# The RG-LRU gate matmuls in four 64x64 quarters of the array, in a hybrid decoder block on eight cores

## The chip, the cores and the metric

The kernel runs on the eight cores of one Trainium2 chip. Every core runs the same program on its own batch element (8 elements of 4096 tokens), and the cores exchange nothing. The time is that of the slowest core, in microseconds (us) on the device.

## The reference

One layer, `x` of 4096 x 1024 per core:

```python
h = RMSNorm(x) * g_pre
rnn_x, rnn_gate, q, k, v, attn_gate, merge = split(h @ W_in)      # 1024,1024,1024,256,256,1024,2048
c = causal_depthwise_conv4(rnn_x)
r = sigmoid(blockdiag(w_a) c + b_a);  i = sigmoid(blockdiag(w_x) c + b_x)   # 16 blocks of 64x64 each
a = exp(-8 r softplus(-lambda));  u = sqrt(1 - a*a) * (i * c);  y[t] = a[t] y[t-1] + u[t]
br_rnn  = (y * silu(rnn_gate)) @ W_rnn_out
br_attn = (window128_sink_alibi_attention(q, k, v) * silu(attn_gate)) @ W_attn_out
merged  = sigmoid(merge + b) gates of both branches, summed
out     = x + RMSNorm(merged @ W_out) * g_post
```

The two block-diagonal products in the line of `r` and `i` are what the change is about.

## The kernel before

The 4096 tokens go in 8 chunks of 512. Channels stand on the 128 partitions for everything but attention's rows, so a product of 1024 x 1024 on a chunk is 8 output tiles, each the sum of 8 matmuls of 128 x 128 weights by 512 columns (`project`, L506). The steps of a chunk on TensorE have names, and a number behind the name is the tile:

- RX and RG (the recurrent input and gate), K, Q: one output tile each. V and AG have tokens on the partitions, 16 matmuls of 256 columns (L543, L516). ML and MO make two tiles each (merge logits; the two branch outputs). O is the last product, 16 matmuls of 256 columns (L640).
- GA: the recurrence's gates of channel tile c, two matmuls (L554 for gate `a`, L556 for gate `x`). A tile of 128 channels is two blocks of 64, so the 128 x 128 weights are half zeros.
- S: scores of one group of four heads, four matmuls on 64 partitions each, two on the lower and two on the upper half of the rows (L568). T and YT are transposes, on TensorE in chunks 0 and 1 and by DMA from chunk 2 on; Ft is the same for the input. PV is the product with V (16 matmuls of 64 columns, L599).

Every engine walks a list of such steps written out by hand: one list for the first chunks, one that is repeated for each chunk, and one for the end (`FIRST_TENSOR`, `TENSOR`, `LAST_TENSOR`, and the same for SYNC, SCALAR, VECTOR, GPSIMD). `S15-` in a list belongs to the chunk before, `Ft0+` to the next one. Within an engine nothing overtakes; between engines semaphores order the work.

The weights don't fit beside the data. They are cut into 38 pieces of 512 KB and pass through a ring of 7 slots (`wring`). In the first chunk GpSimd loads each piece from the float32 input (step C) and SyncE writes it back as bfloat16 to scratch (KS). After that SyncE reloads pieces from scratch (step W, L412), 266 times; the n-th W in the list is the n-th reload in the order in which TensorE uses the pieces. W waits until TensorE has finished with what was in the slot. The same SyncE list holds the loads of x (LX, LR), the stores (ST) and the DMA transposes T (L448), YT (L437) and Ft (L427), and SyncE stands still at the first of them whose wait isn't met.

The output tiles of TensorE take the 8 PSUM banks in turn; a tile waits for its bank to be read. For the gates the path is: ScalarE copies RX out, GpSimd and VectorE make the convolution in `cacc` (CV), ScalarE casts it to `cvb` (CB, L725), TensorE multiplies (GA), ScalarE takes tanh twice and exp (GA, L734 to L740), VectorE and GpSimd go on to the scan (GA, RS, RY). `GA` of TensorE with its wait for the gate weights `wga` and `wgx`, `ring_tiles`, CB of ScalarE, and the loads behind C3 on GpSimd (L1019, L1020) are the code that the change touches beside the lists.

Of the kernel before, what the change touches and what calls it, by code (L numbers as in the profile page):

```python
# [1175 lines left out]
```

## Time and profile before

| | |
|---|---|
| median of three timed runs | 1250.03 us (1247.2 to 1250.44) |
| profiled execution: span of the slowest core (core 2) | 1245.6 us |
| the median less that span | 4.4 us |
| spans of the eight cores | 1229.0 to 1245.6 us |
| TensorE busy, share of the span | 94% |
| VectorE, ScalarE, GpSimd busy | 78%, 67%, 35% |
| mean DMA rate | 206 GB/s |

The span reaches from the first to the last instruction of one core. The profile gives no time for the profiled execution from outside; what the timed runs have beyond a span is launch and end. A busy time counts an instruction from its start to its modelled end. As matmuls overlap, a matmul of 512 columns is shown with some 380 ns though the next starts after 216 ns. Where the time goes on TensorE is therefore read from the starts.

### The profile page before, as it was taken

How to read it: one execution, taken by the hardware profiler on the slowest of the kernel's cores; microseconds unless marked ns; L12 is line 12 of the kernel's file. 1: busy time of each engine (PE TensorE's matmuls, PEld its weight loads, DVE VectorE, ACT ScalarE, POOL GpSimd, SP SyncE). 2: the span in 40 equal slices, each digit the busy share in tenths (PEclk: the TensorE clock that was granted, in tenths of full speed). 3: DMA queues.
4: the chain of work that ended last, by engine and by line, in shares of the span. 5: the costliest groups of instructions: out<-in, count | busy, mean ns of one | idle time of the engine just before them, and what ended most of it. 6: DMA issues, size and time to landing. Idle time of an engine off the chain costs nothing.

```text
span 1245.6 us, 31902 instructions; the slowest of 8 cores (1229.0 to 1245.6 us)
## 1 busy us (share of the span) xinstructions
PE 1175.8 (94%) x7819; PEld 666.3 (53%) x7936; DVE 974.9 (78%) x2512; ACT 835.8 (67%) x2012; POOL 439.7 (35%) x622
## 2 busy tenths in 40 slices
...
GB/s 222 202 210 194 229 210 246 185 221 178 216 137 225 221 155 231 234 211 237 158 170 242 225 223 213 157 225 236 185 238 207 199 254 155 242 240 155 182 222 147
DMA packets 167218, 256.55 MB, mean 206 GB/s; under 512 B 110848, under 2 KB 110976, under 8 KB 167040
## 3 DMA queue, kind: packets, MB, share of 16 engines
...
q14 instruction: 107, 0.88, 0.3%
...
## 4 chain that ended last, share of the span: by engine, by line
PE 74%; DMA 10%; issue 6%; SPq 4%; ACT 3%; DVE 2%; POOL 1%; ACTq 0%; DVEq 0%; POOLq 0%
PE bk L506 55%; PE bk L516 7%; DMA PT<-probs 3%; DMA wring<-scr 3%; PE bk L640 3%; PE bk L568 2%; PE bk L599 2%; PE bk L543 2%; DMA wgx<-wG 1%; ACT probs L799 1%; SPq L427 1%; PE bk L556 1%; PE bk L554 1%; DMA wring<-wP 1%; DMA xres<-x 1%
## 5 line engine op out<-in xcount | busy, mean ns | idle before, releaser
L506 PE MATMUL bk<-hT,wring 128*128 128x512 bf16 x2592 | 594.0, 383 | 24.9 <-DMA wring<-scr 12.0
L506 PEld LDWEIGHTS bk<-hT,wring 128*128 128x128 bf16 x2688 | 258.8, 98 | 328.6 <-issue 39.8
L799 ACT ACTIVATE probs<-SC,nm 128x129 bf16<-128x129 f32 x512 | 205.2, 403 | 68.7 <-DVE nm L931 25.7
L1083 POOL TENSOR_TENSOR mrg<-Mt 128x512 bf16<-128x512 f32 x64 | 84.4, 1321 | 248.6 <-DVE Mt L983 248.2
L931 DVE CUSTOM_DVE_ANT_0 SC<-bk,dmask_sb,dc 128x128 f32<-128x128 f32 x512 | 149.4, 349 | 0.6 <-DVE bk L927 0.2
L869 DVE SCALAR_TENSOR_TENSOR cacc<-xr,pv,cacc 128x512 f32<-128x512 f32 x192 | 136.1, 777 | 9.0 <-POOL xr L1039 5.8
L983 DVE SCALAR_TENSOR_TENSOR Mt<-Mt,bk 128x512 f32<-128x512 f32 x128 | 85.8, 684 | 65.9 <-PE bk L506 57.6
L506 PE MATMUL bk<-yga,wring 128*128 128x512 bf16 x511 | 120.9, 379 | 3.8 <-DVE nm L931 2.1
L815 ACT ACTIVATE Mt<-bk,dc 128x512 f32<-128x512 f32 x128 | 81.7, 682 | 61.0 <-PE bk L506 33.4
L506 PE MATMUL bk<-ygr,wring 128*128 128x512 bf16 x499 | 118.6, 379 | 1.2 <-ACT xr L719 0.5
L927 DVE COPY_PREDICATED bk<-selm,bk 128x256 f32<-128x256 uint8 x256 | 96.9, 424 | 28.0 <-ACT probs L799 15.2
L516 PE MATMUL bk<-wring,hT 128*128 128x256 bf16 x1024 | 117.9, 273 | 0.5 <-DVE TG L881 0.5
L640 PE MATMUL bk<-wring,mrg 128*128 128x256 bf16 x1024 | 115.7, 273 | 2.3 <-POOL mrg L1083 1.6
L1061 POOL TENSOR_TENSOR Wt<-Wt,e 128x512 f32<-128x512 f32 x64 | 90.9, 1441 | 53.9 <-ACT e L745 53.9
L640 PEld LDWEIGHTS bk<-wring,mrg 128*128 128x128 bf16 x1024 | 99.2, 98 | 16.4 <-issue 3.4
L516 PEld LDWEIGHTS bk<-wring,hT 128*128 128x128 bf16 x1024 | 99.2, 98 | 15.7 <-issue 1.1
L1056 POOL TENSOR_TENSOR e<-At 128x512 f32<-128x512 f32 x64 | 66.8, 1049 | 101.5 <-ACT At L740 101.3
L799 ACT ACTIVATION_READ_ACCUMULATOR probs<-SC,nm 128x1 f32 x512 | 96.3, 188 | 0.0
L1049 POOL TENSOR_SCALAR cacc<-xr,pv 128x512 f32<-128x512 f32 x64 | 55.9, 876 | 85.3 <-DVE Wt L876 65.0
L506 PEld LDWEIGHTS bk<-yga,wring 128*128 128x128 bf16 x512 | 49.9, 98 | 64.8 <-issue 5.7
L881 DVE SCALAR_TENSOR_TENSOR TG<-TG,bk 128x512 f32<-128x512 f32 x64 | 43.6, 685 | 47.2 <-ACT TG L751 47.0
L506 PEld LDWEIGHTS bk<-ygr,wring 128*128 128x128 bf16 x512 | 49.1, 98 | 58.3 <-issue 1.3
...
## 6 DMA issues: line engine op xcount, KB each, us to landing
wring<-scr SPq DMA_DIRECT2D x266, 512.0 KB, 6.9
wring<-wP POOLq DMA_DIRECT2D x38, 512.0 KB, 11.0
scr<-wring SPq DMA_DIRECT2D x38, 512.0 KB, 10.3
xres<-x SPq DMA_DIRECT2D x32, 512.0 KB, 7.8
out<-xres SPq DMA_DIRECT2D x32, 512.0 KB, 5.4
xt<-x SPq DMA_DIRECT2D x28, 512.0 KB, 7.9
PT<-probs SPq DMA_TRANSPOSE x96, 4.7
yga<-yg SPq DMA_TRANSPOSE x48, 5.4
```

The source lines that it names most:

```text
L506: ins = e.matmul(bank(key)[:], lhsT=ws[:, d, j * 128:(j + 1) * 128], rhs=rhs[:, d, :], start=(d == 0), stop=(d == 7))
L516: ins = e.matmul(bank(("AG", ch, i))[:, k * 256:(k + 1) * 256], lhsT=hT[ch % 2][:, d, t0:t0 + 128], rhs=ws[:, d, :], start=(d == 0), stop= ...
L640: ins = e.matmul(bank(("O", ch, k))[:, j * 256:(j + 1) * 256], lhsT=mrg[:, m, tt * 128:(tt + 1) * 128], rhs=ws[:, m, :], start=(m == 0), s ...
L799: e.activation(out=P(H)[:, k * w:k * w + 129], in_=SC[s][:, k, :], func=AF.Exp, scale=-1.0, bias=nm[s][:, k:k + 1], accum_out=den[U % 2][: ...
L815: e.activation(out=M(n, k), in_=bank(("ml", ch, 2 * i + k))[:], func=AF.Tanh, scale=0.5, bias=dc[:, DC_HBG + k * 8 + i:DC_HBG + k * 8 + i ...
L869: e.scalar_tensor_tensor(out=cacc[n % 2][:], in0=xr[n % 2][:, k:k + TC], scalar=pv[:, PV_CW + c * 4 + k:PV_CW + c * 4 + k + 1], in1=cacc[n ...
L927: e.copy_predicated(out=sc[:, :, 0, :], mask=selm[:], data=sc[:, :, 1, :]).then_inc(S["sel"], 1)
L931: e.tensor_tensor_reduce(out=SC[s][:, k, 0:128], in0=bank(("s", ch, i, k // 2))[:, k % 2 * 256:k % 2 * 256 + 128], in1=msk, scale=-SLOPES[ ...
L983: e.scalar_tensor_tensor(out=M(n, k), in0=M(n, k), scalar=1.0, in1=bank(("mo", ch, 2 * i + k))[:], op0=ALU.add, op1=ALU.mult).then_inc(fre ...
L1056: e.tensor_tensor(out=e2[:, n % 2, :], in0=A(n), in1=A(n), op=ALU.mult).then_inc(S["e2"], 1)
L1061: e.tensor_tensor(out=W(n), in0=W(n), in1=e2[:, n % 2, :], op=ALU.mult).then_inc(S["u"], 1)
L1083: e.tensor_tensor(out=mrg[:, i, :], in0=M(n, 0), in1=M(n, 1), op=ALU.add).then_inc(S["mrg"], 1)
```

## The change

The 64 steps GA on TensorE become 32 steps GP, each for two channel tiles c0 (even) and c1 (odd). For each of the two gates GP issues four matmuls of 64 rows by 64 columns of weights on 512 data columns: tile c0's blocks stand at (rows 0-63, output 0-63) and (64-127, 64-127), tile c1's blocks at (64-127, 0-63) and (0-63, 64-127). So the four quarters of the array hold four blocks. For that, CB writes the odd tiles with their halves exchanged, in two instructions on 64 partitions in place of one on 128. The gate weights lose their zeros and come with one load of half the size. The four tiles of GP take four banks in turn, and GP waits for both casts. All fifteen lists are written anew, in SyncE's as many steps as before; the pieces are reloaded 266 times as before.

```diff
@@ ring_tiles @@
-    if ph == "GA":
-        return [("ga", ch, i), ("gx", ch, i)]
+    if ph == "GP":
+        return [(g, ch, c) for g in ("ga", "gx") for c in (2 * i, 2 * i + 1)]
@@ build_program @@
-    wG = inp("wG", [2, 128, 8, 128])
+    wG = inp("wG", [128, 8, 128])
-    wga = sb("wga", [128, 8, 128], BF16)
-    wgx = sb("wgx", [128, 8, 128], BF16)
+    wg = sb("wg", [128, 8, 128], BF16)
@@ block.tensor @@
-            def GA(ch, c):
-                n = ch * 8 + c
-                if n == 0:
-                    e.wait_ge(S["ld_wga"], 16)
-                    e.wait_ge(S["ld_wgx"], 16)
-                e.wait_ge(S["cvb"], n + 1)
-                wait_room(e, ("ga", ch, c))
-                e.matmul(bank(("ga", ch, c))[:], lhsT=wga[:, c, :], rhs=cvb[n % 2][:], start=True, stop=True).then_inc(S["tiles"], 1)
-                wait_room(e, ("gx", ch, c))
-                e.matmul(bank(("gx", ch, c))[:], lhsT=wgx[:, c, :], rhs=cvb[n % 2][:], start=True, stop=True).then_inc(S["tiles"], 1)
+            def GP(ch, i):
+                c0, c1 = 2 * i, 2 * i + 1
+                if ch == 0 and i == 0:
+                    e.wait_ge(S["ld_wg"], 16)
+                e.wait_ge(S["cvb"], ch * 8 + c1 + 1)
+                lo, hi = slice(0, 64), slice(64, 128)
+                for g, w0 in (("ga", 0), ("gx", 64)):
+                    ws = slice(w0, w0 + 64)
+                    wait_room(e, (g, ch, c0))
+                    for r in (lo, hi):
+                        ins = e.matmul(bank((g, ch, c0))[r, :], lhsT=wg[r, c0, ws], rhs=cvb[0][r, :], start=True, stop=True)
+                    ins.then_inc(S["tiles"], 1)
+                    wait_room(e, (g, ch, c1))
+                    for r, q in ((hi, lo), (lo, hi)):
+                        ins = e.matmul(bank((g, ch, c1))[q, :], lhsT=wg[r, c1, ws], rhs=cvb[1][r, :], start=True, stop=True)
+                    ins.then_inc(S["tiles"], 1)
@@ block.scalar, CB @@
-                    e.activation(out=cvb[n % 2][:], in_=cacc[n % 2][:], func=AF.Identity).then_inc(S["cvb"], 1)
+                    if i % 2:
+                        e.activation(out=cvb[1][0:64, :], in_=cacc[1][64:128, :], func=AF.Identity)
+                        e.activation(out=cvb[1][64:128, :], in_=cacc[1][0:64, :], func=AF.Identity).then_inc(S["cvb"], 1)
+                    else:
+                        e.activation(out=cvb[0][:], in_=cacc[0][:], func=AF.Identity).then_inc(S["cvb"], 1)
@@ block.gpsimd, C @@
                     if i == 3:
-                        e.dma_start(out=wga[:], in_=wG[0]).then_inc(S["ld_wga"], 16)
-                        e.dma_start(out=wgx[:], in_=wG[1]).then_inc(S["ld_wgx"], 16)
+                        e.dma_start(out=wg[:], in_=wG).then_inc(S["ld_wg"], 16)
@@ _layouts @@
-    wG = np.zeros((2, 128, 8, 128), f)
+    wG = np.zeros((128, 8, 128), f)
     for i, wg in enumerate((w_rg_a[0], w_rg_x[0])):
         for c in range(8):
-            wG[i, 0:64, c, 0:64] = wg[2 * c]
-            wG[i, 64:128, c, 64:128] = wg[2 * c + 1]
+            for half in range(2):
+                r = half if c % 2 == 0 else 1 - half
+                wG[r * 64:r * 64 + 64, c, i * 64:i * 64 + 64] = wg[2 * c + half]
```

The lists, cut to the stretches that the prediction speaks of (SYNC and TENSOR in full):

```diff
@@ FIRST_SYNC @@
-    LD3 LX0 LD2 LX1 LD0 LX2 LX3 LX0+ LX1+ KS0 KS1 KS2 KS3 KS4 KS5 LX2+ LX3+ KS6 KS7 KS8 W0 KS9 KS10 KS11 KS12 W0 KS13 KS14 W0 KS15
...
+    LD0 LD2 LD3 LX0 LX1 LX2 LX3 LX0+ LX1+ LX2+ KS0 KS1 KS2 KS3 KS4 KS5 LX3+ KS6 W0 KS7 KS8 KS9 KS10 KS11 KS12 KS13 W0 W0 KS14
...
@@ SYNC @@
-    W0 T14- W0 W0 LX0+ W0 YT5- W0 W0 W0 T15- T0 YT6- W0 T1 LX1+ T2 W0 YT7- W0 W0 W0 W0 W0 W0 ST3--- LX2+ W0 W0 T3 W0 T4 W0 YT0 T5
-    ST0-- ST1-- W0 W0 T6 T7 W0 YT1 W0 W0 W0 W0 W0 W0 T8 W0 W0 Ft0+ LX3+ W0 W0 ST2-- T9 Ft1+ YT2 W0 T10 LR3-- W0 LR0- W0 T11 LR1-
-    T12 YT3 Ft2+ T13 Ft3+ LR2- YT4 W0 W0 W0
+    W0 W0 W0 W0 W0 LX0+ LX1+ W0 T14- T15- YT5- YT6- ST3--- W0 W0 W0 T0 W0 W0 YT7- W0 W0 T1 T2 W0 W0 W0 W0 W0 W0 T3 ST0-- ST1--
+    W0 W0 W0 T4 T5 W0 T6 T7 W0 LR3-- LR0- LX2+ LX3+ W0 W0 W0 W0 T8 YT0 YT1 T9 Ft0+ LR1- W0 W0 YT2 Ft1+ W0 W0 W0 W0 ST2-- T10
+    LR2- T11 W0 T12 T13 Ft2+ W0 W0 Ft3+ YT3 YT4 W0
@@ FIRST_TENSOR @@
-    Ft0 Ft1 Ft2 Ft3 RX0 RX1 K0 Q0 Q1 GA0 Q2 Q3 GA1 K1 V0 S0 S1 S2 V1 T0 Ft0+ Ft1+ T1 S3 S4 RX2 RX3 S5 S6 T2 S7 AG0 AG1 T3 AG2 T4
-    T5 RG0 RG1 PV0 Q4 PV1 Q5 Q6 Q7 YT0 YT1 AG3 RX4 GA2 GA3 Ft2+ S8 S9 PV2 Ft3+ RX5 T6 T7 RG2 RG3 PV3 S10 S11 T8 T9 AG4 AG5 AG6 AG7
...
+    Ft0 Ft1 Ft2 Ft3 RX0 RX1 K0 Q0 Q1 Q2 Q3 S0 S1 S2 GP0 RX2 V0 RX3 T0 S3 V1 K1 Ft0+ T1 S4 S5 S6 T2 AG0 AG1 T3 S7 Ft1+ T4 AG2 PV0
+    AG3 Q4 RG0 RG1 T5 Q5 RX4 GP1 PV1 RX5 Q6 S8 Q7 S9 S10 T6 T7 RG2 Ft2+ RG3 Ft3+ YT0 PV2 Q0+ Q1+ S11 YT1 YT2 T8 T9 PV3 S12 T10
...
@@ TENSOR @@
-    S14- RG5- O0-- O1-- O2-- O3-- YT4- O4-- O5-- T13- PV5- O6-- O7-- Q0 Q1 Q2 RX0 T14- RX1 K0 GA6- RG6- RG7- GA7- PV6- Q3 S15- S0
-    ML1- T15- S1 S2 K1 V0 YT5- PV7- YT6- RX2 AG0 V1 T0 YT7- AG1 Ft0+ RX3 YT0 AG2 YT1 AG3 RG0 YT2 RG1 GA0 GA1 T1 T2 MO0- S3 S4 S5
-    Q4 Q5 T3 T4 RX4 Q6 RX5 ML2- Q7 MO1- MO2- GA2 PV0 S6 S7 GA3 ML3- YT3 ML4- PV1 T5 MO3- S8 S9 S10 RG2 RG3 PV2 MO4- MO5- RX6 Ft1+
-    RX7 ML5- ML6- PV3 GA4 GA5 ML7- MO6- T6 MO7- S11 S12 S13 ML0 RG4 AG4 T7 T8 PV4 Ft2+ Ft3+ T9 AG5 T10 T11 T12 AG6 AG7
+    S14- YT4- RG5- T13- O0-- O1-- O2-- O3-- O4-- O5-- O6-- PV5- O7-- RX0 RX1 Q0 Q1 Q2 K0 GP3- S15- RG6- RG7- S0 Q3 YT5- K1 ML1-
+    T14- T15- PV6- Ft0+ V0 S1 S2 PV7- AG0 AG1 AG2 V1 YT6- YT7- AG3 Ft1+ T0 T1 RG0 T2 RX2 RX3 RG1 T3 T4 GP0 S3 T5 MO0- S4 Q4 ML2-
+    MO1- RX4 RX5 Q5 Q6 Q7 MO2- T6 T7 T8 GP1 PV0 ML3- S5 S6 S7 ML4- PV1 MO3- ML5- MO4- S8 S9 S10 RG2 RG3 YT0 YT1 YT2 MO5- RX6 PV2
+    ML6- ML7- RX7 S11 GP2 MO6- T9 T10 ML0 MO7- S12 S13 AG4 AG5 PV3 Ft2+ Ft3+ AG6 RG4 YT3 T11 AG7 T12 PV4
@@ SCALAR @@
-    O2-- RG5- O3-- RS2- O4-- O5-- O6-- S14- O7-- Q0 Q1 CB6- CB7- RX0 Q2 RX1 K0 GA6- RG6- Fq0+ RG7- GA7- Q3 S15- S0 ML1- RS3- K1
-    YT5- V0 S1 S2 Ft0+ RX2 YT6- YT7- AG0 CB0 AG1 AG2 CB1 RX3 AG3 V1 RG0 RG1 GA0 GA1 Fq1+ Q4 S3 Q5 Q6 RS0 ML2- CB2 CB3 YT0 S4 YT1
...
+    RG5- O2-- O3-- RS2- O4-- O5-- S14- O6-- RX0 RX1 O7-- CB6- Q0 CB7- Q1 Q2 K0 GA6- GA7- RG6- RG7- S15- Q3 S0 YT5- K1 ML1- Fq0+
+    RS3- V0 AG0 S1 AG1 AG2 Fq1+ CB0 YT6- YT7- S2 RG0 CB1 AG3 RX2 RX3 V1 RG1 YT0 GA0 GA1 S3 S4 YT1 YT2 YT3 Q4 RS0 ML2- Ft0+ Ft1+
...
@@ VECTOR @@
-    O0-- OB3--- O1-- O2-- RG5- SG5- OB0-- PV5- O3-- O4-- T13- O5-- OB1-- O6-- O7-- CV3- RY2- T14- SG6- RG6- PV6- RG7- GA6- S15- S0
-    GA7- S1 T15- T0 SG7- S2 PV7- CV0 AG0 RY3- AG1 AG2 RG0 RG1 AG3 Fh0+ MO0- GA0 GA1 S3 S4 S5 CV1 T1 T2 T3 RY0 MO1- SG0 MO2- PV0
...
+    SG5- O0-- O1-- OB3--- RG5- T13- OB0-- O2-- O3-- O4-- CV3- O5-- OB1-- PV5- O6-- O7-- RY2- S15- GA6- GA7- SG6- RG6- RG7- S0
+    CV0 T14- T15- SG7- PV6- PV7- S1 S2 AG0 RY3- AG1 AG2 AG3 RG0 RG1 Fh0+ T0 S3 GA0 T1 GA1 S4 MO0- CV1 MO1- SG0 RY0 MO2- GA2 PV0
...
@@ FIRST_GPSIMD @@
-    Fq0 C0 C1 Fq1 Fq2 Fq3 Fq0+ C2 C3 CV0 RX0 RX1 C4 CV1 C5 C6 Fq1+ C7 C8 C9 C10 VP0 GA0 GA1 CV2 CV3 RX2 RX3 C11 RS0 Fq2+ Fq3+ C12
...
+    Fq0 C0 C1 Fq1 Fq2 Fq3 C2 C3 C4 C5 CV0 Fq0+ C6 RX0 RX1 CV1 C7 RX2 C8 Fq1+ C9 CV2 CV3 Fq2+ GA0 GA1 VP0 C10 C11 C12 RX3 RS0
...
```

## Rows read from the trace of the kernel before

**Rows 1.** The page: head, busy share and instructions of each engine.

```profile
span 1245.6 us, 31902 instructions; the slowest of 8 cores (1229.0 to 1245.6 us)
PE 1175.8 (94%) x7819; PEld 666.3 (53%) x7936; DVE 974.9 (78%) x2512; ACT 835.8 (67%) x2012; POOL 439.7 (35%) x622
```

**Rows 2.** Windows, core 2: us, busy per engine, granted clock, DMA share, GB/s.

```profile
30.00:40.00 10.00, 3.21 (x13) 1.29 (x12) 4.69 (x6) 3.08 (x6) 2.38 (x5) 0.76 1.05 197
576.00:723.00 147.00, 143.08 (x948) 81.04 (x962) 120.21 (x309) 103.27 (x249) 51.49 (x73) 1.00 0.77 210
```

**Rows 3.** TensorE's waits, core 2: total us, times, longest.

```profile
PE bk L652 <- DVE hb L855: 15.7, 4, 10.8
PE bk L506 <- DMA wring<-scr: 12.0, 6, 3.2
PE bk L554 <- DMA wgx<-wG: 6.8, 1, 6.8
```

**Rows 4.** The same wait on core 1, core 3 and core 6.

```profile
PE bk L506 <- DMA wring<-scr: 6.6, 4, 2.4
...
PE bk L506 <- DMA wring<-scr: 7.8, 5, 2.6
...
PE bk L506 <- DMA wring<-scr: 3.9, 4, 1.4
```

**Rows 5.** Timeline of TensorE: start us, us, line, form, count [idle before].

```profile
599.21 0.38 PE L506 MATMUL bk<-hT,wring 128*128 128x512 bf16 x1
599.52 0.61 PE L568 MATMUL bk<-kbuf,qT 64*128 64x256 bf16 x8
600.07 1.90 PE L506 MATMUL bk<-hT,wring 128*128 128x512 bf16 x8
...
726.17 10.30 PE L506 MATMUL bk<-hT,wring 128*128 128x512 bf16 x47 [2.60 <-DMA wring<-scr]
736.32 0.38 PE L554 MATMUL bk<-cvb,wga 128*128 128x512 bf16 x1
736.53 0.38 PE L556 MATMUL bk<-cvb,wgx 128*128 128x512 bf16 x1
...
760.22 3.66 PE L516 MATMUL bk<-wring,hT 128*128 128x256 bf16 x32
```

**Rows 6.** Weight loads of TensorE, one PV step's first two, and a group's mean.

```profile
604.32 0.10 PEld L599 LDWEIGHTS bk<-vdif,PT 128*128 128x128 bf16 x1 [0.89 <-issue]
604.35 0.10 PEld L599 LDWEIGHTS bk<-vbuf,PT 128*128 128x128 bf16 x1
...
L554 PEld LDWEIGHTS bk<-cvb,wga 128*128 128x128 bf16 x64 | 6.3, 98 | 14.6 <-issue 8.8
```

**Rows 7.** Groups by line, ScalarE's cast.

```profile
L725 ACT ACTIVATE cvb<-cacc 128x512 bf16<-128x512 f32 x64 | 38.9, 628 | 41.3 <-DVE cacc L869 41.2
```

**Rows 8.** Chain and queue at the start: start us, us, what.

```profile
21.55 16.99 DMA wgx<-wG
39.93 4.53 PE bk L506 x16
...
wga<-wG POOLq DMA_DIRECT2D x1, 256.0 KB, 15.7
```

**Rows 9.** SyncE's queue at the chunk boundary.

```profile
714.10 1.19 SPq L448 DMA_TRANSPOSE PT<-probs  x1
715.43 1.23 SPq L427 DMA_TRANSPOSE hT<-hb  x1
716.77 0.53 SPq L406 DMA_DIRECT2D xres<-x  x1
717.45 1.19 SPq L437 DMA_TRANSPOSE yga<-yg  x1
718.79 3.45 SPq L412 DMA_DIRECT2D wring<-scr  x4
```

**Rows 10.** DMA issues: count, KB each, median us to landing; minimum, median, maximum of L412.

```profile
wring<-scr SPq DMA_DIRECT2D x266, 512.0 KB, 6.9
PT<-probs SPq DMA_TRANSPOSE x96, 4.7
...
DMA to landing us min/median/max: 3.1/6.9/15.2
```

More of the change, by code:

```diff
@@ L76 @@
+    W0 W0 T15 W0 YT4 W0 YT5 ST0- W0 YT6 W0 YT7 W0 W0 W0 LR3- LR0 W0 W0 W0 W0 W0 ST1- ST2- ST3- W0 W0 W0 LR1 W0 LR2 W0 LR3 W0 ST0
+    ST1 ST2 ST3
 """.split()
 FIRST_TENSOR = """
-    Ft0 Ft1 Ft2 Ft3 RX0 RX1 K0 Q0 Q1 GA0 Q2 Q3 GA1 K1 V0 S0 S1 S2 V1 T0 Ft0+ Ft1+ T1 S3 S4 RX2 RX3 S5 S6 T2 S7 AG0 AG1 T3 AG2 T4
-    T5 RG0 RG1 PV0 Q4 PV1 Q5 Q6 Q7 YT0 YT1 AG3 RX4 GA2 GA3 Ft2+ S8 S9 PV2 Ft3+ RX5 T6 T7 RG2 RG3 PV3 S10 S11 T8 T9 AG4 AG5 AG6 AG7
-    T10 YT2 YT3 Q0+ Q1+ Q2+ Q3+ S12 S13 S14 PV4 RX6 T11 RX7 ML0 ML1 GA4 PV5 YT4 S15 RG4 GA5 Q4+ RG5 AG0+ T12 T13 AG1+ Q5+ RX0+
@@ new lines @@
+    AG3 Q4 RG0 RG1 T5 Q5 RX4 GP1 PV1 RX5 Q6 S8 Q7 S9 S10 T6 T7 RG2 Ft2+ RG3 Ft3+ YT0 PV2 Q0+ Q1+ S11 YT1 YT2 T8 T9 PV3 S12 T10
+    AG4 AG5 AG6 Q2+ GP2 AG7 RX6 RX7 T11 S13 PV4 ML0 S14 S15 T12 YT3 Q3+ ML1 T13 YT4 T14 RG4 RG5 PV5 K0+ K1+ AG0+ T15 PV6 Q4+ Q5+
+    S0+ GP3 RX0+ RX1+ YT5 AG1+ YT6 PV7 AG2+ AG3+ YT7 RG6 V0+ RG7 V1+ RX2+ S1+ RX3+ Q6+ S2+ S3+ S4+ Q7+ RG0+ RG1+ T0+ T1+ MO0 S5+
+    GP0+ MO1 PV0+ ML2 T2+ T3+ T4+ MO2 PV1+ S6+ S7+ RX4+ RX5+ YT0+ T5+ MO3 ML3 ML4 MO4 GP1+ S8+ PV2+ RG2+ T6+ RG3+ AG4+ S9+ T7+
@@ L99 @@
-    O0- RG4 RG5 PV4 O1- O2- PV5 O3- GA6 GA7 ML0 O4- O5- PV6 O6- O7- RG6 RG7 ML1 PV7 ML2 ML3 MO0 MO1 MO2 ML4 MO3 MO4 ML5 ML6 ML7
-    MO5 MO6 MO7 O0 O1 O2 O3 O4 O5 O6 O7
+    S14- O0-- RG5- O1-- O2-- PV5- O3-- S15- O4-- O5-- O6-- ML1- RX0 Q0 Q1 O7-- RX1 GP3- Q2 Q3 K0 K1 RX2 RX3 PV6- S0 S1 RG6- RG7-
+    Q4 Q5 RG0 Q6 Q7 GP0 S2 RG1 V0 PV7- V1 S3 YT4- AG0 AG1 RX4 AG2 AG3 RX5 MO0- GP1 RG2 RG3 S4 ML2- PV0 S5 S6 ML3- PV1 MO1- MO2-
+    MO3- S7 S8 S9 ML4- RX6 ML5- MO4- MO5- PV2 GP2 S10 ML6- RX7 S11 S12 S13 ML7- PV3 MO6- MO7- S14 S15 AG4 AG5 AG6 AG7 RG4 RG5
@@ L101 @@
+    O0- O1- PV4 PV5 ML0 O2- O3- GP3 O4- O5- O6- O7- RG6 PV6 ML1 PV7 RG7 ML2 ML3 MO0 MO1 MO2 MO3 ML4 MO4 ML5 MO5 MO6 ML6 ML7 MO7
+    O0 O1 O2 O3 O4 O5 O6 O7
 """.split()
 FIRST_SCALAR = """
-    Fq0 Fq1 Fq2 Fq3 Ft0 Fq0+ Ft1 Ft2 Ft3 RX0 RX1 CB0 K0 CB1 Fq1+ GA0 Q0 Q1 GA1 K1 Q2 Q3 V0 S0 V1 S1 S2 Ft0+ Ft1+ S3 RX2 RX3 S4 S5
-    AG0 AG1 AG2 S6 S7 RS0 RG0 CB2 CB3 RG1 Q4 Fq2+ Fq3+ YT0 YT1 AG3 Q5 Q6 Q7 RX4 GA2 GA3 Ft2+ S8 S9 RX5 RG2 Ft3+ RG3 AG4 S10 AG5
-    RS1 S11 YT2 AG6 Q0+ Q1+ YT3 AG7 CB4 Q2+ Q3+ S12 S13 S14 RX6 CB5 RX7 ML0 ML1 YT4 GA4 GA5 RG4 RS2 AG0+ S15 AG1+ Q4+ RG5 RX0+
```

90 lines of the change are left out of this document (44 added, 46 removed).

## The prediction, made before the changed kernel was run

> **What bounds the kernel now.** I read the page first, then windows, then TensorE's waits, then the timeline around single steps. The page [rows 1] has TensorE busy 94% of 1245.6 us, VectorE 78%, ScalarE 67%. A middle chunk [rows 2] repeats every 147 us with TensorE at 143.08 us, the full clock of 2.4 GHz granted (1.00) and the DMA engines 77% busy. So TensorE's stream sets the time, and the rest matters where TensorE waits for it. It waits [rows 3] 15.7 us for the first input, 6.8 us once for the gate weights, and 12.0 us in six places for reloaded weights. The last differs by core: 6.6, 7.8 and 3.9 us on cores 1, 3 and 6 [rows 4]; over all eight the wait of this name has a mean of 6.9. The timed median, 1250.0, is 4.4 us over the span of core 2; I work in changes of the span and add them to 1250.0.
>
> **Units of TensorE time** [rows 5]. From 726.17 on, 47 matmuls of 512 columns take 10.30 us; less the last one's 0.38 that is 9.92 over 46, or 0.216 us each. A gate matmul costs the same: 736.32 to 736.53. 32 matmuls of 256 columns take 3.66 us, 0.109 each. Two S steps together (599.52 to 600.07) take 0.55 us for eight matmuls of 256 columns, which in a row would be 0.87: the two row halves run at once, as four slots of 0.109, 0.436 us. What is left of the 0.55 is 0.11, and ahead of them 599.21 + 0.216 = 599.43 leaves another 0.09. So to enter and leave the split array costs 0.20 us, 0.10 a switch.
>
> **Gates on TensorE.** Before: 128 matmuls x 0.216 = 27.6 us. After: 32 steps GP of eight 64x64 matmuls. If the four quarters run at once, a step streams twice 0.216 us, 32 x 0.432 = 13.8 us: 13.8 gained. The trace shows two row halves at once and nothing of two column halves, so that is the point on which most hangs (first rival).
>
> **Switches.** Going through TensorE's lists chunk by chunk, leaving out T, YT and Ft of chunks 2 on (they issue nothing there), I count 60 visits of S before, 120 switches. The new lists break S up more (10 visits in TENSOR in place of 7): 80 visits of S and 32 of GP, 203 switches, as some GP stand next to S. I price 64x64 next to 64x128 as a switch too. 83 more x 0.10 = 8.3 us lost.
>
> The Trainium skill, "TensorEngine Tiling (Array Packing)", Key Properties, says that a change of the tiling mode drains TensorE; by that rule, the trace agrees, with 0.20 us in and out.
>
> **Weight loads in GP.** Each of the eight matmuls has its own. The second four can load while the first four stream. Within the first four the last quarter starts three loads late. In PV a load starts 0.03 us behind the one before, though one lasts 0.098 [rows 6]. So this is 0 (S shows nothing) to 3 x 0.098 = 0.29 us a step, 0 to 9.4 us in all. I take 3 x 0.03 = 0.09, 2.8 us, since PV's loads are the nearest rows. TensorE in sum: -13.8 + 8.3 + 2.8 = -2.7 us (-5.5 to +3.9).
>
> The same page, Gotcha 2, says that column tiling excludes the fast weight load, and "TensorE: Matmul & The Clock Gate" gives a slow load as columns / 1.2 GHz, an estimate of 0.053 us for 64 columns. With that the stagger would be 0.16 us a step and TensorE's sum about 0; nothing in this trace shows a load of 64 columns.
>
> **The casts.** 32 of 64 are now two instructions. One takes 0.628 us [rows 7], and as the free size stays 512 I price a half-height one the same: +20 us on ScalarE, 836 to 856 us of 1246. Cover is ScalarE's idle third, and in these casts it already waits 41.2 us for VectorE. Behind a cast in its queue stand copies of RX and tanh of AG, for which TensorE needs the bank. Without cover it would be up to 20 us; I take 0. GP waits for both casts and for four banks in a row. In SCALAR both casts stand six steps or more before TensorE's GP. 0, with up to 0.6 us a step if late.
>
> **The start.** TensorE stood at the first gate step until the second gate load landed (a chain piece of 16.99 us from 21.55), and the clock fell to 0.76 in that stretch [rows 2, 8]. Now Q2, Q3 and three S come before GP0, and one load replaces two. The fp32 loads run one after the other at DMA share 1.05, and wgx lands at 38.54 against 21.03 + 15.7 = 36.7 for wga: a gate load takes some 1.8 us of that stream. So at least about 1.8 us is gained even if all that follows waits for weights, at most the 6.8 us plus the slow clock after them. Next late are the pieces behind (RX2, V). I take -3, bounds 0 and -8.
>
> **The weight reload at the chunk boundary.** At 723.6 TensorE has finished O7 and waits 2.60 us for the weights of Q0 [rows 5]. SyncE shows why [rows 9]: T13, Ft3, LR2 and YT4 stand ahead, YT4 goes at 717.45 and the load at 718.79, and a load takes 6.9 us [rows 10], so it lands at 725.7. In the new SYNC the first two loads for after O7 (RX0's and Q0's) stand directly behind T13 and Ft2, ahead of Ft3, YT3 and YT4. On ScalarE S13 now precedes O0 too, which lets T13 go earlier. That can end the wait: -6.9 in the mean of the cores, -12.0 on core 2. But the loads for RG0 and RX2 have moved the other way, behind T14, T15, YT5, YT6 and ST3, where before RG0's stood with 12 us to spare. The chain from S15 on TensorE: RG6 and RG7, tanh and four exps 6.8 us; T15 4.7 [rows 10]; VectorE 1.8; YT6 and ST3 issued 1.7; load 6.9: 21.9 us. TensorE's work from S15 to RG0 (RG6 RG7 S0 Q3 K1 ML1 PV6 V0 S1 S2 PV7 AG0-2 V1 AG3, units as above) is 23.3. A margin of 1.4 us, less than the spread of a load (3.1 to 15.2). I give half of the mean back: -3.5, bounds -12 and 0.
>
> **Sum.** -2.7 - 3 - 3.5 = -9.2; 1250.0 - 9.2 = 1241 us, its own range 1232 to 1248.
>
> **Rivals.** (1) Quarters run only two at a time. For: no row shows column halves at once. Against: S shows row halves at once. GP then has four slots, 32 x 0.432 = 13.8 us more, less the stagger of 2.8, which hides: 1241 + 11 = 1252. Chance 0.17.
>
> The tiling page, Gotcha 1, says that different row tiles can't access the same bank at once; GP's two blocks of one tile do share a bank, and this would cause that rival: four slots if the queue finds the allowed pairs, and in strict order five, which by the same rows is 32 x 1.08 = 34.6 us of streaming and 1259 us. In S each row half writes its own bank, so no row here tests it.
>
> (2) Slower: the loads of RG0 and RX2 come late in each of six chunks. For: the margin of 1.4 us, the long tail of loads. Against: medians just fit. At a chain 4.4 us longer it costs 3 us a chunk, 18 us: 1259. It decides from (9.2 + 3.8) / 6 = 2.2 us a chunk. Chance 0.16.
>
> (3) TensorE gains and then waits for DMA: reloads start when slots come free, so a faster TensorE only waits longer. For: 12.0 us of such waits. Against: DMA share 0.77 in a chunk. 1248. Chance 0.12.
>
> **Numbers.** Forecast 0.55. About 0.3%, 3.8 us, is what a measurement can tell from no change, so faster is below 1246.3, slower above 1253.8. Faster: 0.50 of the forecast, 0.06 of (3), 0.04 of (1). Slower: 0.07 of (1), 0.15 of (2). The rest is the same: 0.18. Range 1230 to 1256: it takes in (1) and (3), the stagger's upper end and most of the forecast; (2), and the case that all of core 2's waits go, are mostly left out.
>
> **What would show it.** Start to start, a GP of some 0.5 us plus 0.2 of switches confirms the quarters; 0.9 or more is (1). Starts of the four matmuls 6 to 30 ns apart confirm the stagger. The wait of project (L506) for reloads should fall from 12.0 us at the first step after O7; if it appears before RG0 or RX2 instead, (2) is at work. TensorE should pass GP0 without a wait for the gate weights. I am wrong in kind if the GP stream takes four slots or the waits for reloads grow.

## The result: about 17 us faster, and the profile after

The changed kernel takes 0.9864 of the time of the kernel before, 95% interval 0.9816 to 0.9912: 17 us of 1250 (11 to 23 by the interval), so about 1233 us where the forecast was 1241. Timed again beside two of the experiments it came to 0.9886 (0.9785 to 0.9987), which is 14 us. Executions in which a die's cores get a lower clock than the others are left out of every comparison here, so that the ratio is not that of the raw medians (1259.5 and 1250.2), and one experiment below has a single time and no ratio.

The page of the changed kernel, its head, the engines and the reloads; it answers to [rows 1, 10]:

```profile
span 1230.0 us, 32273 instructions; the slowest of 8 cores (1217.2 to 1230.0 us)
PE 1180.5 (96%) x8064; PEld 657.3 (53%) x8064; DVE 982.7 (80%) x2512; ACT 861.3 (70%) x2044; POOL 464.7 (38%) x621
...
wring<-scr SPq DMA_DIRECT2D x266, 512.0 KB, 6.4
```

TensorE's busy time stands 5 us above that of [rows 1], though 13.8 us of streaming went. That comparison misleads: [rows 1] is core 2, whose trace has 7819 matmuls beside 7936 weight loads, so that 117 records are missing. Core 6 of the kernel before has all of them:

```profile
PE 1187.6 (96%) x7936; PEld 667.4 (54%) x7936; DVE 972.2 (78%) x2512; ACT 835.4 (67%) x2012; POOL 440.1 (35%) x622
```

On the same core the busy time fell by 7.1 us, to 1180.5, and on each of the eight it fell. Where the time went is read from TensorE's starts. I took three landmarks, the last matmul of O7 of chunk 0, of O7 of chunk 4, and the last matmul of all, as means over the eight cores (us), and in each stretch TensorE's idle time, counted where it was over 0.15 us at a time:

| | start to O7 of chunk 0 | four chunks, to O7 of chunk 4 | to the end | end |
|---|---|---|---|---|
| before | 274.3 (idle 31.1) | 585.9 (7.2) | 369.5 (7.2) | 1229.7 |
| after | 277.6 (34.7) | 576.9 (1.8) | 360.4 (2.2) | 1214.9 |
| difference | +3.3 (+3.6) | -9.0 (-5.4) | -9.1 (-5.0) | -14.8 |

So the start lost, and two stretches gained about 9 us each, somewhat more than half of it idle time. What is left can be split once more. While the granted clock is 0.50 (1.2 GHz in place of 2.4), half of the time in which TensorE works is lost to the clock, an estimate from the trace's clock records. The remainder is the stream of matmuls at full clock:

| after less before | start | four chunks | to the end | sum |
|---|---|---|---|---|
| idle | +3.6 | -5.4 | -5.0 | -6.8 |
| lost to the clock | +0.7 | -0.6 | -1.4 | -1.3 |
| stream | -1.1 | -2.9 | -2.7 | -6.7 |

The lengths and the idle time come from one profiled execution of each kernel; differences under some 2 us in them are not read as results below. The stream repeats better: 1178.6 us before, and 1177.9 to 1178.2 in three experiments with the same matmuls; 1171.9 after, and 1171.1 to 1172.6 in four further profiles with its matmuls.

A window of one repeated chunk, core 6 of the changed kernel (us, busy per engine, granted clock, DMA share, GB/s), against [rows 2]:

```profile
576.00:719.00 143.00, 142.95 (x975) 79.38 (x974) 119.96 (x308) 106.48 (x252) 56.85 (x72) 1.00 0.82 214
```

A chunk now repeats after 143.5 us, and in it TensorE is never idle. In the window of before it was idle for 4 of 147 us: 2.7 us in two waits, and the rest in gaps of 0.05 to 0.16 us, as 14 of that window's matmul records are missing.

TensorE's waits on core 6 (total us, times, longest), against [rows 3, 4]:

```profile
PE bk L659 <- DVE hb L866: 19.5, 5, 12.6
PE bk L647 <- DMA wring<-wP: 8.7, 3, 4.8
PE bk L575 <- ACT qT L772: 4.6, 3, 2.0
...
PE bk L507 <- DVE nm L942: 1.7, 2, 0.9
...
PE bk L647 <- DMA wring<-scr: 0.8, 1, 0.8
```

The wait for the gate weights is gone and that for reloaded weights nearly so: over the eight cores, all lines together, a mean of 7.1 us before and 0.9 after. Before, each of the eight cores waited 0.4 to 2.6 us within 3 us behind O7 of chunks 1 to 3; after, none does. New is 8.7 us in chunk 0's O for pieces that GpSimd loads (`wP`). It stands on core 6 and, with 5.3 us, on core 2 and on no other core; it is why core 6 is the slowest of this execution. It belongs to no core and not to the change alone: in a second profile of the changed kernel it stands on cores 1 and 5 (4.5 and 3.9 us), and in a kernel below whose lists of the first chunks are the old ones core 2 waits 13.6 us there.

The gate steps on TensorE's timeline, core 6 (start us, us, line, form, count), against [rows 5]:

```profile
296.70 0.38 PE L507 MATMUL bk<-hT,wring 128*128 128x512 bf16 x1
297.01 0.40 PE L558 MATMUL bk<-cvb,wg 64*64 64x512 bf16 x2
297.02 0.40 PE L562 MATMUL bk<-cvb,wg 64*64 64x512 bf16 x2
297.25 0.38 PE L558 MATMUL bk<-cvb,wg 64*64 64x512 bf16 x2
297.26 0.38 PE L562 MATMUL bk<-cvb,wg 64*64 64x512 bf16 x2
297.57 0.40 PE L575 MATMUL bk<-kbuf,qT 64*128 64x256 bf16 x4
297.90 0.82 PE L507 MATMUL bk<-hT,wring 128*128 128x512 bf16 x3
```

L558 is tile c0 and L562 tile c1. Four matmuls of 64x64 start within 0.01 us (one by one 0, 3, 6 and 10 ns), and the next four 0.24 us behind: 0.216 of streaming and 0.024 between. From the end of the slot before (296.92) to the first is 0.09, and from the end of the second four's slot (297.47) to S is 0.10. In 244 of the 256 GP steps of the eight cores the first four start within 10 ns. The four quarters run at once.

### The profile page after: what moved, and what is told of

The parts are those of the page before. It is cut to its first block, busy times and chain, and to the rows that moved or that the text cites. A ratio compares the mean times of both kernels' runs of the same rounds, so it can differ in the third digit from the quotient of the medians.

```text
span 1230.0 us, 32273 instructions; the slowest of 8 cores (1217.2 to 1230.0 us)
## 1 busy us (share of the span) xinstructions
PE 1180.5 (96%) x8064; PEld 657.3 (53%) x8064; DVE 982.7 (80%) x2512; ACT 861.3 (70%) x2044; POOL 464.7 (38%) x621
## 4 chain that ended last, share of the span: by engine, by line
PE 90%; DMA 5%; issue 1%; ACT 1%; DVE 1%; POOL 1%; SPq 0%; POOLq 0%; ACTq 0%; DVEq 0%
PE bk L507 64%; PE bk L647 9%; PE bk L517 8%; PE bk L575 3%; DMA wring<-wP 3%; PE bk L544 2%; PE bk L606 2%; PE bk L558 1%; DMA out<-xres 1%; DMA wring<-scr 1%; DMA xres<-x 1%; PE bk L586 0%; ACT hb L712 0%; ACT hT L717 0%; POOL e L1066 0%
## 5 line engine op out<-in xcount | busy, mean ns | idle before, releaser
L507 PE MATMUL bk<-hT,wring 128*128 128x512 bf16 x2688 | 607.2, 381 | 4.8 <-ACT hT L717 2.2
L880 DVE SCALAR_TENSOR_TENSOR cacc<-xr,pv,cacc 128x512 f32<-128x512 f32 x192 | 144.4, 814 | 22.9 <-POOL cacc L1059 12.6
L647 PE MATMUL bk<-wring,mrg 128*128 128x256 bf16 x1024 | 120.6, 278 | 11.2 <-DMA wring<-wP 8.7
L1066 POOL TENSOR_TENSOR e<-At 128x512 f32<-128x512 f32 x64 | 73.5, 1155 | 80.7 <-PE bk L507 50.5
L900 DVE TENSOR_TENSOR_SCAN Wt<-At,hstate,Wt 128x512 f32<-128x512 f32 x64 | 84.4, 1359 | 0.0
L836 ACT ACTIVATE junk<-bk 128x512 bf16<-128x512 f32 x64 | 37.9, 593 | 51.3 <-PE bk L647 49.6
```

The lines of the kernel that those rows point to most:

```text
L507: ins = e.matmul(bank(key)[:], lhsT=ws[:, d, j * 128:(j + 1) * 128], rhs=rhs[:, d, :], start=(d == 0), stop=(d == 7))
L647: ins = e.matmul(bank(("O", ch, k))[:, j * 256:(j + 1) * 256], lhsT=mrg[:, m, tt * 128:(tt + 1) * 128], rhs=ws[:, m, :], start=(m == 0), s ...
L880: e.scalar_tensor_tensor(out=cacc[n % 2][:], in0=xr[n % 2][:, k:k + TC], scalar=pv[:, PV_CW + c * 4 + k:PV_CW + c * 4 + k + 1], in1=cacc[n ...
L900: e.tensor_tensor_scan(out=W(n), data0=A(n), data1=W(n), initial=hstate[:, c:c + 1], op0=ALU.mult, op1=ALU.add).then_inc(S["y"], 1)
```

## The experiments

### Full gate matmuls in the new lists

Theory: the new order and the quarters each bring a part. Rival: the quarters bring all.

```diff
-                lo, hi = slice(0, 64), slice(64, 128)
-                for g, w0 in (("ga", 0), ("gx", 64)):
-                    ws = slice(w0, w0 + 64)
-                    wait_room(e, (g, ch, c0))
-                    for r in (lo, hi):
...
+                for g, w0 in (("ga", 0), ("gx", 128)):
+                    for c in (c0, c1):
+                        wait_room(e, (g, ch, c))
+                        e.matmul(bank((g, ch, c))[:], lhsT=wg[:, c, w0:w0 + 128], rhs=cvb[c % 2][:], start=True, stop=True).then_inc(S["tiles"], 1)
```

The cast is one instruction and the gate load of the old size again.

> The new lists with the gates as before inside each GP step: four matmuls of 128x128 weights (zeros included), the cast of an odd tile in one instruction, one gate load of the old total size. Theory (the gain comes from the lists, which took away TensorE's waits; the quarters only pay for the extra switches): TensorE's stream gets 32 x (0.863 - 0.651) = 6.8 us longer for the gates and about 2.5 us shorter for the 21 places where a GP stood next to an S, the gate load adds up to 2 us at the start: 4 to 6 us slower than the changed kernel, so 10 to 13 us faster than before (ratio 0.990 to 0.992). Rival (the quarters make the gain): most of the 17 us is lost, 1246 to 1250 us, ratio 0.997 to 1.000.

Measured: 0.9936 (0.9902 to 0.997), 8.0 us less than before. Its stretches are 278.5, 581.0 and 362.0, ending at 1221.5. A middle chunk takes 144.5 us where the changed kernel takes 143.4 to 143.9. So the lists bring some 8 us, and the quarters 6.6 (ends of the two profiles) to 9 (ratios). The stream is 1179.6 us here and 1171.9 in the changed kernel, 7.7 apart. The expectation had the sign of one term wrong: where a GP stands next to an S, quarters save more, not less, since they share a switch (0.98 us together, where full matmuls with S would be 0.86 + 0.22 + 0.20 = 1.28). That makes 6.8 + 21 x 0.09 = 8.7 us in all.

### The quarters in the old lists

GP stands where the gates of the odd tile stood; the even tile's place is struck out. Casts, weights and their one load are those of the changed kernel.

```diff
@@ TENSOR @@
-    RX0 T14- RX1 K0 GA6- RG6- RG7- GA7- PV6-
+    RX0 T14- RX1 K0 RG6- RG7- GP3- PV6-
...
-    YT2 RG1 GA0 GA1 T1 T2
+    YT2 RG1 GP0 T1 T2
...
-    MO2- GA2 PV0 S6 S7 GA3 ML3-
+    MO2- PV0 S6 S7 GP1 ML3-
...
```

> The old lists with the quartered gates: GP stands where the odd GA stood, the even GA of TensorE is dropped, all else of the change (casts, layout, one gate load) is in. Theory (lists make the gain): the stream is at most 6.8 us shorter, and the waits at the chunk boundary stay; 2 to 7 us faster than before (ratio 0.994 to 0.998). Rival (quarters make the gain): 12 us faster or more, ratio below 0.990.

Measured: 1.0443 (1.0344 to 1.0542), 55 us slower. Neither theory had that. A chunk takes 155 to 157 us. TensorE's waits on core 0:

```profile
PE bk L505 <- DVE nm L940: 16.9, 8, 3.2
...
PE bk L573 <- DVE TG L890: 11.5, 11, 1.1
PE bk L505 <- ACT At L743: 8.1, 8, 1.5
```

TensorE waits for banks that VectorE's minimum over the scores (`nm`), its product with the recurrent gate (`TG`) and ScalarE's tanh (`At`) still hold. GP takes four banks in a row where GA took two, and the even tile's gates, on which the recurrence waits, come later than before. The end of the profile is 54 us later than before, with the stream unchanged: 41 are idle time, and 13 are lost to the clock, which is granted at half in more stretches. So the reorder is no ornament on the quarters: in these places of the old lists they lose 55 us.

### The quarters at the even tile's place, with S13 moved

GP1 and GP3 of the repeated list stand at the even tile's place, and S13 of ScalarE ahead of O0 (an edit that is tried alone further down). The cut is against the list of the run above.

```diff
@@ TENSOR @@
-    RX0 T14- RX1 K0 RG6- RG7- GP3- PV6-
+    RX0 T14- RX1 K0 GP3- RG6- RG7- PV6-
...
-    MO2- PV0 S6 S7 GP1 ML3-
+    MO2- GP1 PV0 S6 S7 ML3-
```

> Old lists with the quartered gates once more, with two differences from the first such run: in the repeated TensorE list GP1 and GP3 stand where the even GA stood (GA2, GA6) in place of the odd one, and S13 goes ahead of O0 on ScalarE. Theory (the 4.4% of the first such run came from GP standing late, with ScalarE and what is queued on it waiting for it): chunks come back from 156 to about 144 us, and the kernel is 9 to 15 us faster than before, ratio 0.988 to 0.993. Rival (four banks taken at once, or both casts waited for, is what the old lists can't bear): chunks stay above 150 us, ratio above 1.02.

Measured: 1.0081 (1.0049 to 1.0113), 10 us slower than before and between the theory and the rival. A chunk takes 147 us. Of the 45 us between this run and the one above, S13 brings 9 where it is moved alone, so most of the loss was GP's late place, if the two edits add up. What is left is one wait, here on core 7:

```profile
PE bk L505 <- ACT At L743: 13.4, 13, 1.5
```

The mean of the cores is 16.8 us, all lines together, against 11.1 in the kernel above: TensorE comes round to a bank of the gates before ScalarE has taken its tanh.

### The first loads for after O7, later and earlier

In the changed kernel the two loads go behind Ft3, YT3 and YT4 again:

```diff
@@ SYNC @@
-    LR2- T11 W0 T12 T13 Ft2+ W0 W0 Ft3+ YT3 YT4 W0
+    LR2- T11 W0 T12 T13 Ft2+ Ft3+ YT3 YT4 W0 W0 W0
```

> The changed kernel with one edit in the repeated SyncE list: the reloads for RX0 and Q0 go behind Ft3, YT3 and YT4, as they stood before. Theory (their place ends the wait after O7): TensorE waits about 2 us again after each O7, project's wait for reloads grows to 6 to 12 us, and the kernel is 6 to 12 us slower than the changed one, ratio to before 0.992 to 0.996. Rival (it is another move in the lists, such as S13 ahead of O0 on ScalarE, that ends it): within 2 us of the changed kernel, ratio 0.985 to 0.988.

Measured: 0.9853 (0.9794 to 0.9912), no slower than the changed kernel; the waits for reloads have a mean of 1.5 us. My first theory, that the place of these loads ended the wait, fell. SyncE's queue at the end of chunk 3 in this kernel, core 7, which answers to [rows 9], and TensorE there:

```profile
696.77 2.57 SPq L449 DMA_TRANSPOSE PT<-probs  x2
699.49 2.88 SPq L428 DMA_TRANSPOSE hT<-hb  x2
702.52 3.30 SPq L438 DMA_TRANSPOSE yga<-yg  x2
705.97 0.93 SPq L413 DMA_DIRECT2D wring<-scr  x2
...
711.38 1.91 PE L647 MATMUL bk<-wring,mrg 128*128 128x256 bf16 x16
713.13 1.24 PE L507 MATMUL bk<-hT,wring 128*128 128x512 bf16 x5
```

The whole queue is early: the last two transposes of probabilities stand from 696.77, and the load goes, still behind all transposes, at 705.97, 7.2 us before TensorE needs its weights at 713.13. In [rows 9] the last of these transposes went at 714.10 only and the load at 718.79, 4.8 us before TensorE was ready for it at 723.57.

The reverse in the kernel before:

```diff
@@ SYNC @@
-    T12 YT3 Ft2+ T13 Ft3+ LR2- YT4 W0 W0 W0
+    T12 YT3 Ft2+ T13 W0 W0 Ft3+ LR2- YT4 W0
```

> The kernel before with one edit in the repeated SyncE list: the reloads for Q0 and Q1 go directly behind T13, ahead of Ft3, LR2 and YT4. Theory: the wait after O7 falls from about 2 us a chunk to near 0, 5 to 9 us faster than before, ratio 0.993 to 0.996. Rival (T13 itself comes too late, as S13 stands behind O0 on ScalarE): T13 went at 714.10 and the load at 718.79, so the load lands some 3.4 us earlier at best and still about at O7's end; if T13 were the limit, under 2 us faster, ratio 0.998 to 1.000.

It has one time, 1238.7, too little for a ratio. Its profile is clear on the wait: the end is at 1221.6 against 1229.7, and the waits for reloads are down from a mean of 7.1 us to 1.1. So moving these loads ahead also ends the wait, from the other side. Either cure is enough; the changed kernel has both.

### One step of ScalarE moved in the kernel before

What held T13 back? ScalarE's own timeline in the kernel before, at the same place (core 2):

```profile
707.12 0.60 ACT L774 ACTIVATE sg<-bk 128x512 f32<-128x512 f32 x1 [0.27 <-PE bk L516]
711.09 0.60 ACT L825 ACTIVATE junk<-bk 128x512 bf16<-128x512 f32 x1 [3.37 <-PE bk L640]
711.67 0.40 ACT L799 ACTIVATE probs<-SC,nm 128x129 bf16<-128x129 f32 x1
...
713.42 0.41 ACT L799 ACTIVATE probs<-SC,nm 128x129 bf16<-128x129 f32 x1
```

ScalarE stands 3.37 us for O0's tile and only then does S13's four exps, whose input had been there; T13 follows at 714.10, 0.27 us after the last. Theory: this order alone makes the reload late. Rival: it is one of several reasons.

```diff
@@ SCALAR @@
-    RG4 ML0 AG4 YT3 AG5 YT4 S12 AG6 AG7 O0- S13 Ft3+ O1-
+    RG4 ML0 AG4 YT3 AG5 YT4 S12 AG6 AG7 S13 O0- Ft3+ O1-
```

> The kernel before with one edit in the repeated ScalarE list: the four exps of S13 go ahead of O0's square instead of behind it; SyncE's list is the old one. In the trace of before ScalarE stood 3.4 us for O0's tile with S13 behind it, so T13 could not go before 714.1, and the reloads stand behind T13. Theory (S13 behind O0 is what made the reload late): T13 and all behind it go some 3 to 4 us earlier, the wait after O7 falls from a mean of 6.9 us to under 2, and the kernel is 5 to 9 us faster than before, ratio 0.993 to 0.996. Rival (the reloads' own place in SyncE's list is the cause): under 2 us, ratio 0.998 to 1.000.

Measured: 0.9926 (0.9897 to 0.9955), 9.2 us less, with one step of one list moved and full gate matmuls. The waits for reloads fall from a mean of 7.1 us to 1.1, the stretches are 272.7, 580.3 and 366.8. The theory holds. Of the 9.9 us by which the end moved 7.5 are idle time and 2.0 the clock; the stream differs by 0.5. So this one step brings alone as much as all the new lists together with full matmuls (8.0). The rest of the new lists earns its keep with the quarters: with this step but otherwise the old lists they were 10 us slower than before, with the new lists 17 faster. Core 1 of this kernel at the boundary, where core 2 had 2.60 us of idle time in [rows 5]:

```profile
702.83 2.57 PE L640 MATMUL bk<-wring,mrg 128*128 128x256 bf16 x22
705.24 4.05 PE L506 MATMUL bk<-hT,wring 128*128 128x512 bf16 x18
```

### The last lists alone

The changed kernel gains 9.1 us after O7 of chunk 4, most of which the forecast's sum did not have. Here the kernel before has the new last lists, with each GP written as two GA.

```diff
@@ LAST_TENSOR, and so in LAST_SYNC, LAST_SCALAR, LAST_VECTOR, LAST_GPSIMD @@
-    O0-- S14- O1-- O2-- O3-- O4-- RG5- O5-- PV5- O6-- O7-- S15- ML1- RX0 YT4- Q0 Q1 Q2 GA6- GA7- RX1 K0 K1 PV6- RG6- RG7- Q3 Q4 S0
+    S14- O0-- RG5- O1-- O2-- PV5- O3-- S15- O4-- O5-- O6-- ML1- RX0 Q0 Q1 O7-- RX1 GA6- GA7- Q2 Q3 K0 K1 RX2 RX3 PV6- S0 S1 RG6-
...
```

> The kernel before with the five lists of the end (LAST_...) taken from the changed kernel, each GP in them written out as two GA steps with full matmuls; the first and the repeated lists are the old ones. Theory (the end's lists make some 7 us of the gain, as the time from the sixth chunk's O7 to the last O is that much shorter in the changed kernel and in the run with full matmuls): 5 to 8 us faster than before, ratio 0.994 to 0.996. Rival (that stretch is shorter only because work was moved out of it into the chunks ahead): no faster than before by more than 2 us, ratio 0.998 to 1.002.

Measured: 1.0002 (0.9963 to 1.0042), nothing. The stretch is 368.7 us against 369.5. Its idle time is the same, 7.0 us against 7.2, under other names. Core 0 of the kernel before, then core 1 of this one:

```profile
PE bk L506 <- DMA yga<-yg: 2.6, 1, 2.6
```

```profile
PE bk L640 <- POOL mrg L1083: 4.7, 2, 3.0
```

The waits for transposes (1.5 us for `yga`, 1.5 for `PT` in the mean) go; but O at the seam then waits for GpSimd's merge, 4.7 us in place of 1.6; that the old repeated lists leave this work in another state is my reading, which no run tests. With the new repeated lists ahead of them the new last lists have neither wait: 2.2 us of idle time in the changed kernel, 1.7 in the one with full matmuls. The new repeated lists with the old last ones were not run, so how much of this needs the new last lists is open.

### One cast for odd tiles

In the changed kernel the cast of an odd tile is one instruction on 128 partitions. Its halves are then not exchanged, so the odd tiles get the gates of their other half.

```diff
-                    if i % 2:
-                        e.activation(out=cvb[1][0:64, :], in_=cacc[1][64:128, :], func=AF.Identity)
-                        e.activation(out=cvb[1][64:128, :], in_=cacc[1][0:64, :], func=AF.Identity).then_inc(S["cvb"], 1)
-                    else:
-                        e.activation(out=cvb[0][:], in_=cacc[0][:], func=AF.Identity).then_inc(S["cvb"], 1)
+                    e.activation(out=cvb[n % 2][:], in_=cacc[n % 2][:], func=AF.Identity).then_inc(S["cvb"], 1)
```

> The changed kernel with one cast of 128 partitions for an odd tile in place of two on 64; the halves are then not exchanged, so the gates of odd tiles are computed from the wrong half. It takes 20 us of work off ScalarE. Theory (the casts lie under ScalarE's idle third): within 2 us of the changed kernel, ratio to before 0.985 to 0.988. Rival (the second cast delays the copies of RX and the tanh of AG, and with them banks): 4 us faster than the changed kernel or more, ratio under 0.983.

Measured: 0.9877 (0.9824 to 0.993), the changed kernel's own value within the intervals. The 20 us more on ScalarE cost nothing. The casts of the changed kernel by form (busy us, mean ns):

```profile
L733 ACT ACTIVATE cvb<-cacc 64x512 bf16<-64x512 f32 x32 | 20.1, 628 | 0.8
...
L736 ACT ACTIVATE cvb<-cacc 128x512 bf16<-128x512 f32 x32 | 20.0, 625 | 0.5 <-PE bk L507 0.5
```

### Two tries at the start

First, the old order of the first loads, and GpSimd's last pieces ahead of the merges:

```diff
@@ FIRST_SYNC @@
-    LD0 LD2 LD3 LX0 LX1 LX2 LX3 LX0+
+    LD3 LX0 LD2 LX1 LD0 LX2 LX3 LX0+
@@ GPSIMD @@
-    MO4-- O7--- RS1- MO5-- C35-- C36-- C37-- MO6--
+    C35-- MO4-- C36-- O7--- RS1- MO5-- C37-- MO6--
```

> The changed kernel with two edits of lists: SyncE's first loads in the order of before (x first, then the norm's gain, the mask later), and on GpSimd the loads of the pieces for O (C35, C36) ahead of the merge steps MO4 and MO5 in place of behind them. Theory: TensorE's first transposes come at 10.8 instead of 12.6 us and the waits of O in chunk 0 (8.7 us on core 6, 5.3 on core 2) shrink by 2 us: 2 to 4 us faster than the changed kernel, ratio to before 0.982 to 0.985. Rival (the start is bound by the stream of weight pieces, and a core's wait for them only moves): within 1 us of the changed kernel, ratio 0.986.

Measured: 0.9897 (0.9819 to 0.9974), no better. O7 of chunk 0 is at 283.0, 5 us later than in the changed kernel: TensorE's waits for banks that ScalarE's tanh of the merge logits (`Mt`) empties rose from 1.3 to 6.2 us in the mean. GpSimd's copies of the pieces now stand ahead of its part of the merge (MO4), and the queue behind pays for it.

Then the edit of FIRST_SYNC alone:

> The changed kernel with one edit: SyncE's first loads in the order of before. The last run with this and with the earlier pieces for O reached the first O7 5 us later than the changed kernel. Theory (the earlier pieces of O did that, since GpSimd then stands in a wait ahead of the merge steps): O7 of chunk 0 at 275 to 277 us in the mean of the cores, 1 to 2 us faster than the changed kernel, ratio to before 0.983 to 0.986. Rival (the order of the first loads did it): O7 of chunk 0 at 281 us or later, ratio 0.989 or more.

Measured: 0.9872 (0.9807 to 0.9938); O7 of chunk 0 at 275.8, the end at 1213.9 against 1214.9. A gain of 1 us, if it is one, can't be told from none. The changed kernel beside it:

> The changed kernel again, for a second estimate of its ratio, timed on one chip with the two runs beside it. If the gain is steady: ratio 0.984 to 0.989.

Measured: 0.9886 (0.9785 to 0.9987), end at 1217.8, O7 of chunk 0 at 278.1.

## Why the prediction was right in sign, and short in size

**The quarters.** Right: all four run at once, and the first rival is out. The Trainium skill's "TensorEngine Tiling (Array Packing)", Gotcha 1, by which row tiles can't use the same bank at once, would by the prediction's rows have given 1259 us; the trace disagrees, as the two row halves that write one bank start 3 ns apart.

**TensorE's sum.** Mis-sized, -2.7 forecast and -6.7 found. Two terms were too large. The first is the stagger of the weight loads, 2.8 us in the sum. The loads of one GP, core 6, and their group:

```profile
297.01 0.11 PEld L558 LDWEIGHTS bk<-cvb,wg 64*64 64x64 bf16 x2 [0.42 <-issue]
297.02 0.11 PEld L562 LDWEIGHTS bk<-cvb,wg 64*64 64x64 bf16 x2
...
L562 PEld LDWEIGHTS bk<-cvb,wg 64*64 64x64 bf16 x128 | 5.3, 104 | 0.0
```

A load lasts 104 ns, but four start within 10, and a GP costs 0.024 us extra, 0.8 us in all. PV's loads [rows 6], 0.03 apart into the whole array, were the wrong neighbour; S, which showed nothing, was the right one. By Gotcha 2 of the same page of the Trainium skill it would be an estimated 0.16 us a step, which the trace doesn't show either. The price of GP's switches held: 0.65 us from the slot before a lone GP to the slot behind it leaves 0.20 for in and out, and one switch is saved where GP and S touch. With -13.8, 8.3 and 0.8 the sum is -4.7. The second term is that of the 20 further visits of S, 4.0 of the 8.3: with full matmuls the new lists have a stream of 1179.6 us, 1.0 to 1.7 more than the four profiles with the old lists. Why these visits cost so little I can't say. The quarters themselves are -7.7 (1179.6 to 1171.9), where the terms for GP alone give -8.7.

**The casts.** Right, 0.

**The start.** Wrong in sign: -3 forecast, +3.3 found. TensorE did pass the gate weights without its wait of 6.1 us. But the step failed at what is late next: I named RX2 and V. The waits for the first input rose by 2.6 us in the mean. In SyncE's list x now stands behind the mask and the norm gain, but putting it back won 0.9 of that only, so most of it is open. TensorE waits 4.9 us for ScalarE's copies of Q (`qT`), and 1.8 us for `nm`; both were 0.2 in this stretch before. The loss is more than one profile's chance: four kernels with the old lists of the first chunks reach O7 at 272.7 to 274.6, four with the new ones and the same loads at 275.7 to 278.1. Windows of ten us show that the slow clock was moved, not removed: first core 2 of the kernel before, behind the window from 30 us in [rows 2], then core 6 of the changed kernel.

```profile
40.00:50.00 10.00, 9.65 (x54) 4.89 (x54) 2.35 (x11) 8.37 (x14) 1.58 (x3) 0.90 1.04 193
```

```profile
30.00:40.00 10.00, 8.17 (x41) 3.46 (x39) 6.24 (x18) 6.13 (x12) 1.74 (x4) 1.00 1.04 157
40.00:50.00 10.00, 8.83 (x44) 4.80 (x45) 5.75 (x27) 8.72 (x30) 0.79 (x2) 0.66 0.81 278
```

The granted clock is 1.00 where it was 0.76, and 0.66 in the next ten us where it was 0.90; in both it is at half for 6.8 us, in the changed kernel after a wait of 2.0 us at S. On cores 2 and 6 the pieces for O of chunk 0 are late besides; I had not looked at that.

**The reload at the boundary.** Right in kind, the term too small: -3.5 forecast, -6.2 found. Halving the mean was caution without a row. And the cause that stood first, the place of the two loads in SYNC, is not needed; ScalarE's order, which stood behind it as a second reason ("S13 now precedes O0 too"), does nearly all of it by itself (7.1 to 1.1). The queue of the changed kernel, core 6, against [rows 9]:

```profile
704.18 1.50 SPq L449 DMA_TRANSPOSE PT<-probs  x1
705.84 1.23 SPq L428 DMA_TRANSPOSE hT<-hb  x1
707.22 0.98 SPq L413 DMA_DIRECT2D wring<-scr  x2
...
717.40 1.91 PE L647 MATMUL bk<-wring,mrg 128*128 128x256 bf16 x16
719.15 2.11 PE L507 MATMUL bk<-hT,wring 128*128 128x512 bf16 x9
```

T13 goes 15.0 us before project's first matmul; in [rows 5, 9] it was 12.1, of which TensorE stood idle for 2.6. The loads of RG0 and RX2 behind T15 and YT6 cost nothing: no core waits for them, and the second rival is out. The third is out as well: TensorE got faster and its waits for DMA fell.

**What was not in the sum.** The last stretch, -9.1 us: -5.0 of idle time, which the new last lists behind the old repeated ones don't lose, -2.7 of the stream, and -1.4 of clock. On core 6 of the kernel before, where TensorE waited 4.7 us for `PT` until 1102.07, this window has a granted clock of 0.91:

```profile
1100.00:1140.00 40.00, 37.52 (x232) 19.89 (x233) 29.82 (x86) 21.83 (x66) 10.44 (x12) 0.91 0.64 187
```

The changed kernel has 1.00 there on every core.

So the 8 us between the forecast and the result are errors of both signs; that they partly cancel, and that 1233 still lies in the range from 1230 on, is luck in part. In the profiles, where the end moved by 14.8 us and I had 9.2: the start (idle time and clock) came out 7.3 worse, TensorE's sum 4.0 better, the reloads 2.7 better, and 6.2 of other waits and clock, most of it in the last stretch, were not in the sum.
